# Six of eight row scalings ahead of the router move from VectorE to GpSimd, with the router's small matmuls and waits reordered

## The diff under test

GpSimd scales chunks 2 to 7, reading a copy of the 1/rms rows that VectorE puts into SBUF (the place that onehot_t has later); VectorE keeps chunks 0 and 1 and runs its rankings without large operations between them. GpSimd leaves the seventh square out of its sum, and TensorE sums it by itself. The router's matmuls of chunks 4 and 5 and the bias matmuls move from the middle of the last block of the output projection to behind it. The position matmuls write bank 3 in place of bank 0 and come after the transposes of chunk 4 in layer 0 and of chunk 7 in layer 1, where they came after chunk 6; VectorE takes the positions ahead of the low part of chunk 3 in layer 0 and chunk 6 in layer 1. The transposes of chunks 1 and 2 write banks 2 and 0.

```diff
         y_lo = nc.alloc_sbuf_tensor_at("y_lo", [P, D], F32R, offset=area_at + 4096)
+        rstd_row = nc.alloc_sbuf_tensor_at("rstd_row", [P, T], F32, offset=M.at)
         onehot_t = M.sb("onehot_t", [P, 4, S], F32R)
...
         s_xt, s_xev = sem("s_xt"), sem("s_xev")
-        s_rw, w_half, n_acc = sem("s_rw"), sem("w_half"), sem("n_acc")
+        s_rw, w_half, n_acc, n_row = sem("s_rw"), sem("w_half"), sem("n_acc"), sem("n_row")
         part_hi = sem("part_hi")
...
-        TOK_BANK = [1, 3, 2, 4, 5, 6, 7, 4]
+        TOK_BANK = [1, 2, 0, 4, 5, 6, 7, 4]
         SQUARE_AT = [0, 1, 2, 3, 1, 2, 3, 1]
-        SUM_STEPS = 2
+        SUM_STEPS = 3
...
                 nt, width = 2 * ns, ns * S
-                for c in range(1, 7):
+                for c in range(1, 6):
                     pool.wait_ge(n_sqc, l * KC + c + 1)
                     if c > 1:
-                        pool.wait_ge(n_acc, l * 6 + c - 1)
+                        pool.wait_ge(n_acc, l * 5 + c - 1)
                     pool.tensor_tensor(nsq[:, 0, 0:width], nsq[:, 0, 0:width], nsq[:, SQUARE_AT[c], 0:width], ALU.add).then_inc(n_acc, 1)
+
+                i = 2 * l + 1
+                pool.wait_ge(n_row, l + 1)
+                for k in range(2, KC):
+                    if k >= 4:
+                        pool.wait_ge(n_h[i], ns * (k - 3))
+                    pool.tensor_tensor(nsq[:, k % 4, 0:width], x_t[:, k, 0:width], rstd_row[:, 0:width], ALU.mult).then_inc(n_x, 1)
...
                         if c >= 4:
-                            act.wait_ge(n_acc, l * 6 + c - 3)
+                            act.wait_ge(n_acc, l * 5 + c - 3)
                         act.activation(nsq[:, SQUARE_AT[c], 0:width], x_t[:, c, 0:width], ACT.Square).then_inc(n_sqc, 1)
...
                             ins.then_inc(w_half, 1)
-                            pe.wait_ge(o_ev, l * KC + 6)
-                            router_strips(4)
-                            router_strips(5)
-                            pe.wait_ge(r_ce, l + 1)
-                            for t in range(nt):
-                                pe.matmul(bank[0][:, t * E:(t + 1) * E], col[0:E, 56 + t // 2:57 + t // 2].to_broadcast([E, P]),
-                                          ident[0:E, 0:E], start=True, stop=True)
                     ins.then_inc(used, 1)
...
                         ins.then_inc(r_cs, 1)
-                pe.wait_ge(n_acc, (l + 1) * 6)
+                pe.wait_ge(o_ev, l * KC + 6)
+                router_strips(4)
+                router_strips(5)
+                pe.wait_ge(n_acc, (l + 1) * 5)
                 column_sums(bank[3], nsq[:, 0, :], 0, nt, False).then_inc(n_suc, 1)
-                pe.wait_ge(o_ev, l * KC + 7)
-                router_strips(6)
-                pe.wait_ge(n_sqc, (l + 1) * KC)
-                column_sums(bank[3], nsq[:, SQUARE_AT[7], :], 7, nt, True).then_inc(n_suc, 1)
-                router_strips(7).then_inc(r_lt, 1)
-
-                def strip_sums(l=l, nt=nt):
-
-                    pe.wait_ge(r_le, l + 1)
-                    for t in range(nt):
-                        ins = pe.matmul(bank[2][:, t * E:(t + 1) * E], logit_t[:, (t % 2) * P:(t % 2 + 1) * P],
-                                        strip_sum[:, t // 2 if ns == 2 else 2, :], start=True, stop=True)
-                    ins.then_inc(r_lg, 1)
-
-                strip_sums()
+                for c in (6, 7):
+                    pe.wait_ge(o_ev, l * KC + c + 1)
+                    ins = router_strips(c)
+                    if c == 7:
+                        ins.then_inc(r_lt, 1)
+                    pe.wait_ge(n_sqc, l * KC + c + 1)
+                    column_sums(bank[3], nsq[:, SQUARE_AT[c], :], c, nt, c == KC - 1).then_inc(n_suc, 1)
+                pe.wait_ge(r_le, l + 1)
+                pe.wait_ge(r_ce, l + 1)
+                for t in range(nt):
+                    pe.matmul(bank[2][:, t * E:(t + 1) * E], logit_t[:, (t % 2) * P:(t % 2 + 1) * P], strip_sum[:, t // 2 if ns == 2 else 2, :],
+                              start=True, stop=True)
+                    ins = pe.matmul(bank[0][:, t * E:(t + 1) * E], col[0:E, 56 + t // 2:57 + t // 2].to_broadcast([E, P]), ident[0:E, 0:E],
+                                    start=True, stop=True)
+                ins.then_inc(r_lg, 1)
+
                 norm(2 * l + 1, width)
...
                     chosen, ne = (sel, E) if l < DEPTH - 1 else (grank, 4)
-                    pe.matmul(bank[0][:, 0:nt * ne], const2[:, C2_TRI:C2_TRI + P], chosen[:, 0:nt, :], start=True, stop=False,
+                    pe.matmul(bank[3][:, 0:nt * ne], const2[:, C2_TRI:C2_TRI + P], chosen[:, 0:nt, :], start=True, stop=False,
                               skip_group_check=True)
                     for d in range(1, nt + 1):
-                        ins = pe.matmul(bank[0][:, d * ne:(nt + 1) * ne], ones, chosen[:, 0:nt + 1 - d, :], start=False, stop=(d == nt),
+                        ins = pe.matmul(bank[3][:, d * ne:(nt + 1) * ne], ones, chosen[:, 0:nt + 1 - d, :], start=False, stop=(d == nt),
                                         skip_group_check=True)
...
                     pe.wait_ge(n_h[2 * l + 1], ns * (k + 1))
-                    if k == 6:
-                        pe.wait_ge(n_x, (2 * l + 2) * KC)
                     if k == 7:
...
                     ins.then_inc(q_tok, 1)
-                    if k == KC - 2:
+                    if k == (4 if ns == 2 else KC - 1):
                         positions()
...
                 dve.reciprocal(rstd[:, 0:nt], col[:, 0:nt]).then_inc(n_rstd, 1)
-                sc = score[:, 0:nt, :]
                 dve.wait_ge(r_lg, l + 1)
                 dve.wait_ge(n_rstd, i + 1)
+                sc = score[:, 0:nt, :]
                 then(dve.tensor_tensor(sc, bank[2][:, 0:nt * E].rearrange("p (t e) -> p t e", e=E),
...
                 def scaled(k):
-                    if k >= 4:
-                        dve.wait_ge(n_h[i], ns * (k - 3))
                     dve.tensor_tensor(nsq[:, k % 4, 0:width], x_t[:, k, 0:width], bank[7][:, 0:width], ALU.mult).then_inc(n_x, 1)
...
                     dve.wait_ge(s_pos, l + 1)
-                    dve.tensor_copy(placed[:, 0:nt + 1, 0:ne], bank[0][:, 0:(nt + 1) * ne].rearrange("p (t e) -> p t e", e=ne)).then_inc(s_placed, 1)
+                    dve.tensor_copy(placed[:, 0:nt + 1, 0:ne], bank[3][:, 0:(nt + 1) * ne].rearrange("p (t e) -> p t e", e=ne)).then_inc(s_placed, 1)
                     dve.wait_ge(s_placed, l + 1)
...
                 scaled(1)
-                scaled(2)
-                scaled(3)
+                dve.tensor_copy(rstd_row[:, 0:width], bank[7][:, 0:width]).then_inc(n_row, 1)
...
-                def rank_of_four(values, ranks, scratch, between):
+                def rank_of_four(values, ranks, scratch):
...
                         then(dve.tensor_tensor(ranks[:, :, 0:4 - d], ranks[:, :, 0:4 - d], scratch[:, :, 0:4 - d], ALU.subtract))
-                        between(d)
                 four = lambda ap: ap.rearrange("p t (g f) -> p (t g) f", f=4)
-                rank_of_four(four(bi), four(rk), four(cm), lambda d: scaled(3 + d))
+                rank_of_four(four(bi), four(rk), four(cm))
                 then(dve.tensor_scalar(rk, rk, 1.5, None, ALU.is_lt))
...
                 then(dve.tensor_reduce(g2.rearrange("p t g -> p (t g)"), four(cm), AX.X, ALU.add))
-                scaled(7)
-                rank_of_four(g2, gr, cmp[:, 0:nt, 0:4], lambda d: low(d - 1))
+                rank_of_four(g2, gr, cmp[:, 0:nt, 0:4])
                 by_group = gr.rearrange("p t g -> p (t g)")[:, :, None].to_broadcast([P, 4 * nt, 4])
...
                     dve.tensor_tensor(four(se), four(rk), by_group, ALU.mult).then_inc(s_se, 1)
-                low(3)
-                take_positions()
-                for k in range(4, KC):
+                for k in range(KC):
+                    if k == (3 if ns == 2 else 6):
+                        take_positions()
                     low(k)
```

## The computation

```python
def rms_norm(x, g):
    y = x * lax.rsqrt(jnp.mean(x * x, axis=-1, keepdims=True) + EPS)
    return y * g
def modulate(h, shift, scale):
    return h * (1 + scale) + shift
def grouped_moe(h, router_w, router_b, w_gate, w_up, w_down):
    ht = h.reshape(-1, shp[-1])
    scores = jax.nn.sigmoid(ht @ router_w)
    biased = scores + router_b
    grp_score = lax.top_k(biased.reshape(-1, 4, 4), 2)[0].sum(-1)
    sel_group = jnp.argmax(grp_score, axis=-1)
    in_group = (jnp.arange(16) // 4)[None, :] == sel_group[:, None]
    _, idx = lax.top_k(jnp.where(in_group, biased, NEG_INF), 2)
    w = jnp.take_along_axis(scores, idx, axis=-1)
    w = w / jnp.sum(w, axis=-1, keepdims=True)
    gates = jnp.sum(jax.nn.one_hot(idx, 16) * w[..., None], axis=1)
    hid = jax.nn.silu(einsum('td,edf->tef', ht, w_gate)) * einsum('td,edf->tef', ht, w_up)
    return einsum('tef,efd->td', hid * gates[:, :, None], w_down)
# per layer
xl = xl + mod_l[2] * (ml @ w_out[l])
hl = modulate(rms_norm(xl, norm2_g[l]), mod_l[3], mod_l[4])
xl = xl + mod_l[5] * grouped_moe(hl, router_w, router_b, ...)
```

## The kernel as it stood

| | before |
|---|---|
| median of 3 | 970.13 us |
| profiled execution, its own time | 972.0 us |
| span of the profiled execution | 970.2 us |
| TensorE matmul busy | 883.2 us (91%) |
| VectorE busy | 554.9 us (57%) |
| ScalarE busy | 452.5 us (47%) |
| GpSimd busy | 79.2 us (8%) |
| mean granted clock | 0.932 |

### Its profile

The page is one execution under the profiler, slowest core; times in us unless marked ns, Lnnn a source line. Parts: engine busy times, 40 slices in busy tenths (PEclk is TensorE's granted clock), DMA queues, the critical chain, the costliest instruction groups (busy, mean ns, idle before and its releaser), DMA issues. The chain is left out here.

```text
span 970.2 us, 15426 instructions
## 1 busy us (share of the span) xinstructions
PE 883.2 (91%) x6138; PEld 753.9 (78%) x6138; DVE 554.9 (57%) x824; ACT 452.5 (47%) x613; POOL 79.2 (8%) x107
## 2 busy tenths in 40 slices
PE   2899999999999789999999567999999889999986
PEld 2679866767787589999999456887778779999984
DVE  1253313247633777777777464434275568978963
ACT  2263112135422745666666437322353557767744
POOL 0103002600004000000000132002200200000000
PEclk9799999999999589999999856999999879999996
DMA  9693897791112037888888792279071319999911
GB/s 324 222 300 123 282 322 229 254 302 45 45 58 87 1 116 263 296 288 289 292 299 284 248 253 80 88 227 294 1 223 55 128 46 304 348 341 332 348 63 44
DMA packets 165444, 197.51 MB, mean 204 GB/s; under 512 B 11346, under 2 KB 152572, under 8 KB 165372
## 3 DMA queue, kind: packets, MB, share of 16 engines
q1 hardware_dynamic: 160720, 180.70, 58.3%
q10 hardware_dynamic: 3500, 11.64, 3.1%
q0 software_dynamic: 1152, 4.19, 1.3%
HBM read 187.09 MB, written 9.44 MB: 203 GB/s over the span
## 5 line engine op out<-in xcount | busy, mean ns | idle before, releaser
L2016 DVE TENSOR_TENSOR w_lo<-raw,w_hi 128x2048 fp32r<-128x2048 f32 x96 | 219.6, 2291 | 38.0 <-ACT w_hi L1015 37.4
L1015 ACT ACTIVATE w_hi<-raw 128x2048 fp32r<-128x2048 f32 x96 | 183.6, 1913 | 65.8 <-PE bank L1160 56.8
L1158 PE MATMUL bank<-h_hi,w_hi 128*128 128x512 f32 (+3 forms) x304 | 110.1, 362 | 11.4 <-DVE h_lo L1826 9.8
L1158 PE MATMUL bank<-w_hi,xg_hi 128*128 128x256 f32 x384 | 111.7, 291 | 1.8 <-DVE xg_lo L2177 1.2
L1159 PE MATMUL bank<-w_lo,xg_hi 128*128 128x256 f32 x384 | 109.2, 284 | 0.0
L1160 PE MATMUL bank<-w_hi,xg_lo 128*128 128x256 f32 x384 | 109.2, 284 | 0.0
L1160 PE MATMUL bank<-h_hi,w_lo 128*128 128x512 f32 (+3 forms) x304 | 106.3, 350 | 0.0
L1159 PE MATMUL bank<-h_lo,w_hi 128*128 128x512 f32 (+3 forms) x304 | 106.2, 349 | 0.0
L1158 PEld LDWEIGHTS bank<-w_hi,xg_hi 128*128 128x128 f32 x384 | 74.2, 193 | 2.1 <-issue 2.1
L1158 PEld LDWEIGHTS bank<-h_hi,w_hi 128*128 128x128 f32 (+1 forms) x304 | 57.9, 190 | 22.4 <-issue 8.2
L1159 PEld LDWEIGHTS bank<-w_lo,xg_hi 128*128 128x128 f32 x384 | 74.3, 193 | 0.0
(11 more groups left out here) (290 smaller groups left out, 1695.2 us busy)
## 6 DMA issues: line engine op xcount, KB each, us to landing
raw<-in_ada_w SPq DMA_DIRECT2D x48, 1024.0 KB, 10.1
raw<-in_moe_w_gate SPq DMA_DIRECT2D x32, 1024.0 KB, 5.9
raw<-in_moe_w_up SPq DMA_DIRECT2D x32, 1024.0 KB, 6.5
raw<-in_moe_w_down SPq DMA_DIRECT2D x32, 1024.0 KB, 5.4
raw<-in_w_in SPq DMA_DIRECT2D x14, 1024.0 KB, 9.5
raw<-in_w_out SPq DMA_DIRECT2D x8, 1024.0 KB, 9.8
y_rows<-y_sb ACTq DMA_DIRECT2D x16, 512.0 KB, 4.8
na_bias<-in_na_rpb SPq DMA_DIRECT2D x4, 384.0 KB, 8.9
```

The lines of the kernel that those rows point to most:

```text
L1015: act.activation(w_hi[slot][:, :, :], raw[q][:, :, :], ACT.Copy).then_inc(split_hi, 1)
L1158: pe.matmul(dst, w_hi_, x_hi_, start=first, stop=False)
L2016: dve.tensor_tensor(w_lo[slot][:, :, :], raw[q][:, :, :], w_hi[slot][:, :, :].bitcast(F32), ALU.subtract).then_inc(split_lo, 1)
```

## Forecast, written ahead of the run

The router stage's chain up to the first expert's gather, VectorE's in layer 0, was taken as the bound. Gains of 2.5 + 1.5 = 4 us, less about 0.3 us for handoffs, gave 966.4 us, range 963.2 to 970.8.

## On the chip

The kernel now needs 0.73% more time.

The changed kernel takes 974.62 us (median of 8, 970.86 to 979.32); the kernel before, run beside it, 968.57 us (median of 8, 964.67 to 972.0). The ratio is 1.0073, with a 95% interval of 1.0047 to 1.0099: 6.05 us slower by the medians. The forecast was 966.4 us, with a range of 963.2 to 970.8.

A forecast was written before the change was run, and what follows sets the result against it.

The forecast's parts named there:

- the selection would come 4.5 to 5 us earlier: Layer 0, router stage: VectorE, rid of six scalings of about 0.69 us, ends the selection 4.5 to 5 us earlier.
- The way to the other side: Router stage: GpSimd scalings of 2.3 us or more beside the ranking delay the last chunk; about 973 us; slower: chance 0.10.
- nothing was counted for the bias matmuls: Bias matmuls of 0.59 us return to the chain behind the projection; earlier strips roughly pay for them, so nothing counted.
- the gather was to start about 1.8 us earlier: Layer 0: of the earlier selection only about 1.8 us reaches the gather; ScalarE and TensorE must still finish eight chunks.
- the low cast to gain another 0.7: Layer 0: VectorE's freed time lets the low cast start with less delay, perhaps another 0.7 us.
- 1.5 us was taken: Layer 1, router stage: with half the width, a gain of 1.5 us.
- the forecast's sum: Both layers' router stages: 2.5 + 1.5 = 4 us gained, less about 0.3 us for new handoffs, giving 966.4 us.

## Review

### Why the prediction was wrong

The forecast was 966.4 us, in a range of 963.2 to 970.8; the kernel became 6.05 us slower (ratio 1.0073, 1.0047 to 1.0099).

**The main cause: GpSimd's scalings stop VectorE's ranking.** Six GpSimd multiplications of 128x512 fill 7.40 us in layer 0, and in that time VectorE's small operations on SBUF take 1.2 us each in place of 0.2, about as long as one multiplication. The ranking, from the first scaling to the selection, takes 13.57 us. With GpSimd's multiplications cut to one column and nothing else changed it takes 7.59 us, and the kernel 966.15 us, 8.5 us less than the changed one by the medians. With all scalings back on VectorE and the rest of the change kept, the kernel takes 971.86 us, 0.31% above the kernel before; the changed one is 0.73% above it. Six multiplications of that size added to the kernel before, needed by nothing, make the selection 5.98 us later in layer 0 and raise the time from 970.77 to 976.58 us. In layer 1 the same stretch takes 9.27 us in the changed kernel and 6.40 with one column.

**The step that failed: the selection would come 4.5 to 5 us earlier.** It took every other VectorE operation at its old duration. Freed of the scalings the ranking does shrink by 4.8 us (12.36 to 7.59), as forecast; with GpSimd beside it, it grows by 1.2 us. The way to the other side was named, but with the roles the wrong way round: a GpSimd add had taken 3.39 us beside VectorE where it takes 1.29 undisturbed, and from this it was concluded that GpSimd would be late, with a limit of 2.3 us for each scaling. GpSimd took 1.23 us for each and was never late. The row of 3.39 us showed that the two engines exclude each other, and not which of them loses: against one VectorE operation of 2.3 us GpSimd waits once, while a chain of 0.2 us operations against six of 1.23 us waits six times. The Trainium skill, page SBUF — State Buffer, section Who interferes with whom, says that a VectorE instruction with two SBUF inputs contends with a GpSimd instruction that reads SBUF, that the port pair they share is an exclusive lock, and that the order of issue decides who blocks. The trace agrees: the stretched operations last 1.2 us, and a scaling that reads PSUM and one SBUF input kept 0.69 us in the midst of GpSimd's products.

**A second step failed: nothing was counted for the bias matmuls.** These small matmuls of the router were taken at 0.59 us, and as roughly paid for by the router's strip matmuls, which now come earlier. The row of 0.59 us was the last four of eight, which took 1.06 us inside the projection. In the changed kernel the eight stand in layer 0 among the strip sums ahead of the spread of 1/rms, and the granted clock had already fallen from 2.4 to 1.2 GHz: sixteen small matmuls took 0.27 us each, where the eight before had taken 0.13, and the spread 2.08 us in place of 1.41. The new order alone took the kernel to 974.43 us from 969.63 us (ratio 1.005, 1.0033 to 1.0067), with 3.1 us more between the residual update of chunk 6, the last but one, and the first scaling in layer 0. With the bias matmuls alone put back into the projection, 2.7 us of that went, and the time was level with the kernel before (ratio 0.9996, 0.9964 to 1.0027). That the projection ended 1.8 us earlier behind that residual update did not pay: the clock fell earlier behind it too. With the bias matmuls outside the projection it fell 8.5 to 9.7 us behind the update, in four traces, and with them inside 11.1 to 12.6 us, in four others. The mean of the stretch's length and the time of the fall is 12.9 to 13.0 us in all eight. So the loss is, by an estimate in which everything behind the fall runs at half speed, the earlier fall and not the small matmuls' own work.

**Right, once the contention was away.** By the order of waits the gather was to start about 1.8 us earlier in layer 0 behind the first scaling, and the low cast to gain another 0.7. With one-column scalings the gather came 15.31 us behind the first scaling where it had been 17.04, 1.7 us earlier, and the first low cast of the gathered rows, with which the experts start, gained 1.3 more. In layer 1, where 1.5 us was taken, the one-hot came 0.8 us earlier (10.25 against 11.04). There the position matmuls now follow the transposes of chunk 7, whose bank waits for the fourth low part, and all low parts stand behind the selection. The time with one column, 966.15 us, is near the forecast of 966.4, but not by the forecast's sum: in layer 0 the same trace is 0.6 us longer than before from the residual update to the low cast, as the earlier fall of the clock takes back what the ranking gave, and against the kernel before the interval of its ratio (0.9978, 0.9955 to 1.0001) just includes no change.

**The new place of the position matmuls made the late selection dearer.** In layer 0 they stand between the transposes of chunks 4 and 5. As the selection came late, TensorE idled for 4.96 us ahead of them, three chunks had to follow, and the selection-to-gather time rose from 4.68 to 7.05 us. In the kernel before with unneeded GpSimd products, where the selection came as late but the position matmuls kept their old place, it stayed 4.67 us. The low cast, which follows the gather's start sooner, gave 1.3 us of it back. In layer 1 the time from the selection to the one-hot rose from 1.98 to 3.85 us in every kernel with the new places, the one-column one too, so this part is not contention. Three low parts that had stood inside the ranking now stand behind it with the others; in the changed kernel TensorE sat idle for 3.95 us until VectorE's low parts let it go on with the transposes of chunk 7, and the position matmuls follow these.

The parts in layer 0 make 3.1 us (order), 1.2 (ranking), 2.4 (selection to gather) and -1.3, together 5.4 us; layer 1 adds 2.5 us up to its one-hot, of which 1.9 lie behind the selection. That is 7.8 us in the two profiled executions, which themselves differ by only 2.3 us (974.33 and 972.0); the medians differ by 6.05 us. Between the stages, from layer 0's low cast to layer 1's residual update, the kernel before took 415.0 us and the changed one 410.5. In the six other traces it is 410.5 to 413.4 us, with 410.5 behind one of the shortest stages and 411.9 behind the longest, so these 4.5 us go with the single execution and are not given back for the late stage. How the 7.8 us of the two traces and the 6.05 of the medians fit together is not shown further, nor why the clock falls where it does from run to run.

### What to carry to other kernels

Before work moves from VectorE to GpSimd, look at what VectorE does in that stretch: in a chain of short SBUF operations on the critical path each can wait for a whole GpSimd operation, and then the move costs more than it frees. Before small matmuls are taken out of TensorE's dense run into the sparse chain behind it, look at when the clock falls: here it fell 8.5 to 9.7 us behind the same residual update with them outside and 11.1 to 12.6 us with them inside, and each small matmul behind the fall took 0.27 us in place of 0.13.

### What the hardware showed that was not expected

- A VectorE operation on 32 to 64 elements per partition took as long as GpSimd's 512-element multiplication beside it (1.18 to 1.32 us), and this six times in a row in the changed kernel; even a copy of 128x64 from SBUF to SBUF (1.23 us in place of 0.20) was held. GpSimd lost at most a little: six took 7.40 us, and 7.99 us as spare products.
- A VectorE operation that reads one input from PSUM and one from SBUF was not held (0.69 us beside GpSimd and without it).
- The granted clock fell although TensorE was shown 100% busy with small matmuls in the same microsecond (0.58 in the window of 316 to 317 us). In layer 0 the fall came 3.1 to 5.7 us behind the last projection matmul, in eight traces. It moved between runs with the same code there (12.6, 11.2 and 11.1 us behind the residual update of chunk 6), and with it the stretch from that update to the first scaling: 13.31, 14.60 and 14.66 us.
